# Seven edits at the stage boundaries of a two-layer encoder trunk: conditioning row, decay tables, order of matmul parts, output in quarters

**Profile.** How to read it: one execution, slowest core, us unless ns; L and a number is a source line. 1 busy time by engine, 2 the same in 40 slices (tenths; PEclk the granted TensorE clock), 3 DMA queues, 4 the chain that set the end, 5 groups by cost and what they waited for, 6 DMA issues and landing times.

```text
span 1088.7 us, 13246 instructions
## 1 busy us (share of the span) xinstructions
PE 1032.8 (95%) x5124; PEld 857.1 (79%) x5124; DVE 902.4 (83%) x886; ACT 653.9 (60%) x544; POOL 147.1 (14%) x100
## 2 busy tenths in 40 slices
PE   1889999998999999999989999999989999999997
PEld 1888886685888888888868898989678888888885
DVE  6788878868989989899986688686879998898986
ACT  4543246444777777777765453344657776777774
POOL 0686003000000000001003244412000000000100
PEclk9999999999999999999999999999999999999999
DMA  9947888781899989999975764747449999899992
GB/s 373 418 170 316 327 333 336 289 338 39 297 365 354 393 332 365 378 362 375 420 269 219 320 265 180 307 156 308 157 175 368 350 396 355 322 390 374 373 375 90
DMA packets 48144, 335.53 MB, mean 308 GB/s; under 512 B 5450, under 2 KB 5706, under 8 KB 8656
## 3 DMA queue, kind: packets, MB, share of 16 engines
q1 hardware_dynamic: 46640, 329.90, 77.8%
q0 software_dynamic: 576, 1.60, 0.7%
q10 hardware_dynamic: 864, 3.15, 0.7%
HBM read 330.93 MB, written 4.19 MB: 308 GB/s over the span
## 4 chain that ended last, share of the span: by engine, by line
PE 77%; DVE 9%; DMA 4%; ACT 4%; POOL 3%; issue 2%; SPq 0%; DVEq 0%; ACTq 0%; POOLq 0%
PE ps L654 32%; PE ps L413 18%; PE ps L678 13%; PE ps L477 8%; DVE w_low L302 3%; DMA ring<-stream_dram 3%; ACT w_high L294 2%; DVE ring L1194 2%; PE ps L585 2%; DMA area<-decay_dist_dram 1%; PE ps L663 1%; POOL scratch L1128 1%; POOL xn L1127 1%; PE ps L802 1%; POOL xn L1130 1%
## 5 line engine op out<-in xcount | busy, mean ns | idle before, releaser
L302 DVE TENSOR_TENSOR w_low<-ring,w_high 128x2048 fp32r<-128x2048 f32 x260 | 602.8, 2325 | 112.6 <-ACT w_high L294 110.3
L294 ACT CAST w_high<-ring 128x2048 fp32r<-128x2048 f32 x260 | 496.4, 1912 | 215.3 <-DMA ring<-stream_dram 56.0
L654 PE MATMUL ps<-w_high,h_high 128*128 128x512 f32 x512 | 161.1, 396 | 3.4 <-DVE h_low L1537 3.4
L654 PE MATMUL ps<-w_low,h_high 128*128 128x512 f32 x512 | 158.3, 391 | 0.0
L654 PE MATMUL ps<-w_high,h_low 128*128 128x512 f32 x512 | 157.9, 390 | 0.0
L654 PEld LDWEIGHTS ps<-w_high,h_low 128*128 128x128 f32 x512 | 96.1, 188 | 20.7
L654 PEld LDWEIGHTS ps<-w_low,h_high 128*128 128x128 f32 x512 | 96.1, 188 | 20.6
L654 PEld LDWEIGHTS ps<-w_high,h_high 128*128 128x128 f32 x512 | 93.3, 188 | 21.4 <-DVE h_low L1537 3.8
L477 PE MATMUL ps<-h_high,w_high 128*128 128x256 f32 x304 | 87.0, 286 | 4.4 <-DVE w_low L302 3.1
L1149 POOL DMA_INDIRECT x<-y_kept_dram,back_i x4 | 10.8, 2694 | 586.8 <-DMA y_kept_dram<-scratch 586.2
L477 PE MATMUL ps<-h_low,w_high 128*128 128x256 f32 x304 | 86.8, 285 | 0.0
(11 more groups left out here) (214 smaller groups left out, 1346.0 us busy)
## 6 DMA issues: line engine op xcount, KB each, us to landing
ring<-stream_dram SPq DMA_DIRECT2D x308, 1024.0 KB, 7.2
y_kept_dram<-scratch ACTq DMA_DIRECT2D x6, 512.0 KB, 8.4
rows<-gate_bias_dram SPq DMA_DIRECT2D x4, 512.0 KB, 9.2
x<-x_dram SPq DMA_DIRECT2D x1, 1024.0 KB, 10.9
out_dram<-xn SPq DMA_DIRECT2D x2, 512.0 KB, 2.7
c_row<-c_row_dram SPq DMA_DIRECT2D x1, 512.0 KB, 4.5
area<-decay_dist_dram SPq DMA_DIRECT2D x1, 512.0 KB, 14.1
rows<-final_g_dram SPq DMA_DIRECT2D x1, 512.0 KB, 4.1
```

Of the source, the lines that this page charges most:

```text
L294: act.copy(w_high[:, m % SPLIT], ring[:, n % RING]).then_inc(high_ready, 1)
L302: dve.tensor_tensor(w_low[:, m % SPLIT], ring[:, n % RING], w_high[:, m % SPLIT].bitcast(F32), ALU.subtract).then_inc(low_ready, 1)
L654: last = pe.matmul(ps[:, 2 * (e % 2) + h, :], a[:, k, (g % 2) * P:(g % 2 + 1) * P], w[:, m % SPLIT, kc, h * 512:(h + 1) * 512], start=(k = ...
```

**Old kernel.**

| what | value |
|---|---|
| time, median of 3 runs | 1090.01 us (1089.83 to 1092.29) |
| profiled execution, its own time | 1090.53 us |
| its span | 1088.7 us |
| busy share of TensorE (PE), VectorE, ScalarE, GpSimd | 95%, 83%, 60%, 14% |
| share of the chain that ended last: PE, VectorE, DMA, ScalarE, GpSimd | 77%, 9%, 4%, 4%, 3% |
| mean granted TensorE clock | 0.994 |
| memory traffic | 308 GB/s over the span |

**Reference program.**

```python
def reference(x, c, ...):
    c_act = jax.nn.silu(c)
    for i in range(DEPTH):                      # 2
        mod = c_act @ w_ada[i] + b_ada[i]
        sh1, sc1, g1, sh2, sc2, g2 = [m[:, None, :] for m in jnp.split(mod, 6, axis=-1)]
        h = _rmsnorm(x, norm_g[i, 0]) * (1 + sc1) + sh1
        y = _retention_mixer(h, ...) if i == 0 else _gmlp_mixer(h, ...)
        x = x + g1 * y
        h = _rmsnorm(x, norm_g[i, 1]) * (1 + sc2) + sh2
        x = x + g2 * _grouped_moe(h, router_w, router_b, w_gate_up[i], w_down[i])
    return _rmsnorm(x, final_g)

def _retention_causal(q, k, v, log_gamma, include_diag):
    ...
    decay = jnp.where(mask[None], jnp.exp(log_gamma[:, None, None] * jnp.where(mask, diff, 0.0)[None]), 0.0)
    scores = jnp.einsum('bhncd,bhnmd->bhncm', qc, kc) * decay[None, :, None]
    ...
```

**Modification.** Seven edits. (1) The conditioning row is loaded once, spread over the partitions by two matmuls into PSUM, and activated from there. (2) The decay of a head is the product of two exponentials: ScalarE takes both straight from the distances with the scale log gamma, and GpSimd does one multiplication instead of two scalings and an addition. (3) All four granules of retention group 0 run high parts of the activations first, not the first granule alone. (4) In the experts' preamble there are nine filler matmuls instead of five, the low part of token tile 0 is formed ahead of `h_of`, and two small constants ahead of `add_output(0)`. (5) Behind the gather, high and low parts are made half by half, and the first up granule runs its high parts before it waits for the low ones. (6) In the gMLP output one low split stands before the work on the next piece. (7) The final norm and the store go by halves of a tile.

```diff
             sp.dma_start(small[:, :], small_in).then_inc(small_s, 16)
-            sp.dma_start(c_row[:, :], c_in.to_broadcast([P, D])).then_inc(c_row_s, 16)
+            sp.dma_start(c_row[0:1, :], c_in).then_inc(c_row_s, 16)
             load(0)
...
             for t in range(TT):
-                sp.wait_ge(out_ready, t + 1)
-                sp.dma_start(out[t * P:(t + 1) * P, :], xn[:, t, :]).then_inc(stored, 16)
-            sp.wait_ge(stored, 16 * TT)
+                for h in range(2):
+                    sp.wait_ge(out_ready, 2 * t + h + 1)
+                    sp.dma_start(out[t * P:(t + 1) * P, h * 512:(h + 1) * 512], xn[:, t, h * 512:(h + 1) * 512]).then_inc(stored, 16)
+            sp.wait_ge(stored, 2 * 16 * TT)
...
+                k0 = 2 * m
                 pe.wait_ge(high_ready, m + 1)
...
                         if w is w_high:
-                            pe.wait_ge(h_high_s, kc + 1)
+                            pe.wait_ge(h_high_s, k0 + kc + 1)
                         for cc in range(8):
                             pe.matmul(ps[:, cc // 2, (cc % 2) * SEQ:(cc % 2 + 1) * SEQ],
-                                      w[:, m % SPLIT, kc, cc * P:(cc + 1) * P], h_high[:, kc, :],
-                                      start=(kc == 0 and w is w_high and cc % 2 == 0), stop=False, skip_group_check=True)
-                pe.wait_ge(h_low_s, 1)
+                                      w[:, m % SPLIT, kc, cc * P:(cc + 1) * P], h_high[:, k0 + kc, :],
+                                      start=(m == 0 and kc == 0 and w is w_high and cc % 2 == 0), stop=False,
+                                      skip_group_check=True)
+                pe.wait_ge(h_low_s, m + 1)
                 for kc in range(2):
...
                         ins = pe.matmul(ps[:, cc // 2, (cc % 2) * SEQ:(cc % 2 + 1) * SEQ],
-                                        w_high[:, m % SPLIT, kc, cc * P:(cc + 1) * P], h_low[:, kc, :],
+                                        w_high[:, m % SPLIT, kc, cc * P:(cc + 1) * P], h_low[:, k0 + kc, :],
                                         start=False, stop=False, skip_group_check=True)
...
             pe.wait_ge(set_up, 1)
+            pe.wait_ge(c_row_s, 16)
+            for h in range(2):
+                last = pe.matmul(ps[:, h, :], ones[0:1, :], c_row[0:1, h * 512:(h + 1) * 512], start=True, stop=True)
+            last.then_inc(c_row_spread, 1)
             pe.wait_ge(const_s, 16)
...
                     m = 4 * i + j
-                    if i == 0:
-                        if j:
-                            pe.wait_ge(h_low_s, j + 1)
                     if j == 3:
...
                                 last.then_inc(scores_done, 1)
-                    if m == 0:
+                    if i == 0:
                         last = dense_cols_first(m)
...
                 stage = 2 * layer + 1
-                keep_going(7, 5)
+                keep_going(7, 9)
                 turn_xn(stage)
...
                 def group(g, first, last_group=False):
+                    def up_first():
+                        for kc in range(2):
+                            for w in (w_high, w_low):
+                                if kc == 0:
+                                    pe.wait_ge(high_ready if w is w_high else low_ready, m0 + 1)
+                                for h in range(2):
+                                    pe.matmul(ps[:, h, :], h_high[:, kc, 0:P], w[:, m0 % SPLIT, kc, h * 512:(h + 1) * 512],
+                                              start=(kc == 0 and w is w_high), stop=False)
+                        pe.wait_ge(hg_low, 2 * GROUPS * layer + 1)
+                        for kc in range(2):
+                            for h in range(2):
+                                last = pe.matmul(ps[:, h, :], h_low[:, kc, 0:P], w_high[:, m0 % SPLIT, kc, h * 512:(h + 1) * 512],
+                                                 start=False, stop=False)
+                        last.then_inc(w_used, 1)
...
                         if kind == "up":
-                            if s in (0, 2):
-                                pe.wait_ge(hg_low, 2 * (GROUPS * layer + g) + 1 + s // 2)
-                            if s == 4 and first:
-                                pe.wait_ge(banks_free, 2 * layer + 1)
-                            up(e, j, s)
+                            if first and s == 0:
+                                pe.wait_ge(hg_high, 2 * GROUPS * layer + 1)
+                                up_first()
+                            else:
+                                if s in (0, 2):
+                                    pe.wait_ge(hg_low, 2 * (GROUPS * layer + g) + 1 + s // 2)
+                                if s == 4 and first:
+                                    pe.wait_ge(banks_free, 2 * layer + 1)
+                                up(e, j, s)
                         else:
...
-            act.wait_ge(c_row_s, 16)
-            act.activation(c_row[:, :], c_row[:, :], ACT.Silu).then_inc(c_row_ready, 1)
             act.wait_ge(small_s, 16)
             act.activation(c_act[:, :], small_of("c"), ACT.Silu).then_inc(c_ready, 1)
+            act.wait_ge(c_row_spread, 1)
+            act.activation(c_row[:, :].rearrange("p (b n) -> p b n", b=2), ps[:, 0:2, :], ACT.Silu).then_inc(c_row_ready, 1)
             act.wait_ge(c_ready, 1)
...
                         step(m + LEAD)
-                    if i == 0 and j < HEADS:
-                        act.wait_ge(dist_ready, j + 1)
-                        act.activation(prob[:, j, :], prob[:, j, :], ACT.Exp).then_inc(decay_ready, 1)
+                    if i == 0:
+                        if j == 0:
+                            act.wait_ge(decay_s, 16)
+                            act.wait_ge(lg_ready, 3)
+                            act.wait_ge(xn_turned, 4)
+                        if j >= 2:
+                            act.wait_ge(decay_ready, j - 1)
+                        act.activation(prob[:, j, :], dist[:, 0, :], ACT.Exp, scale=lg[:, 5, j:j + 1])
+                        act.activation(scratch[:, j % 2, :], dist[:, 1, :], ACT.Exp, scale=lg[:, 5, HEADS + j:HEADS + j + 1])\
+                           .then_inc(dist_ready, 1)
                 if i < 2:
...
-                def gathered_high(g):
+                def gathered_high(g, halves=(0, 1)):
                     two = slice((g % 2) * P, (g % 2 + 1) * P)
-                    for half in range(2):
+                    for half in halves:
                         if g % 2 == 0:
...
                 modulate((0, 1), 0).then_inc(gathered_act, 1)
+                gathered_high(0, (0,))
                 act.wait_ge(gather_done, 8 * layer + 3)
                 modulate((4, 5), 2).then_inc(gathered_act, 1)
-                gathered_high(0)
+                gathered_high(0, (1,))
                 group(0, True)
...
-            pool.wait_ge(decay_s, 16)
-            pool.wait_ge(lg_ready, 3)
-            pool.wait_ge(xn_turned, 4)
-            back = scratch[:, 0, :]
             for h in range(HEADS):
-                pool.tensor_scalar(prob[:, h, :], dist[:, 0, :], lg[:, 5, h:h + 1], None, ALU.mult).then_inc(pool_chain, 1)
-                pool.tensor_scalar(back, dist[:, 1, :], lg[:, 5, HEADS + h:HEADS + h + 1], None, ALU.mult).then_inc(pool_chain, 1)
-                pool.wait_ge(pool_chain, 2 * h + 2)
-                pool.tensor_tensor(prob[:, h, :], prob[:, h, :], back, ALU.add).then_inc(dist_ready, 1)
                 pool.wait_ge(dist_ready, h + 1)
+                pool.tensor_tensor(prob[:, h, :], prob[:, h, :], scratch[:, h % 2, :], ALU.mult).then_inc(decay_ready, 1)
...
                     piece_down(kp + 2)
-            add_output(0, GATE_ROW[0, G1])
             by_place = over_f[:, 12:16]
...
             link(dve.tensor_scalar(back_base[:, :], iota[:, 0:GROUPS - 1], float(P), -NOWHERE, ALU.mult, ALU.add))
+            add_output(0, GATE_ROW[0, G1])
             SC, BI = 15, 14
...
                     store_gate(11, 4)
-                h_of(stage, h_moe, False)
-                for t in range(TT):
+                def low_tokens(t):
                     dve.wait_ge(xn_high_s, TT * layer + t + 1)
                     dve.tensor_tensor(xn_low[:, t, :], xn[:, t, :], xn_high[:, t, :].bitcast(F32), ALU.subtract).then_inc(xn_low_s, 1)
+                low_tokens(0)
+                h_of(stage, h_moe, False)
+                low_tokens(1)
                 split_low(dve, m0 + LEAD - 1)
...
                 modulate((2, 3), 1).then_inc(gathered_dve, 1)
+                gathered_low(0, (0,))
                 dve.wait_ge(gather_done, 8 * layer + 4)
                 modulate((6, 7), 3).then_inc(gathered_dve, 1)
-                gathered_low(0)
+                gathered_low(0, (1,))
                 find_gates()
...
                         take(0, {0: (2, 3), 1: (4, 5)}.get(kp, ()))
+                    if i == 2 and kp == 0:
+                        step(mixer_m("out", 1, 3) + LEAD)
```

(10 more changed lines are left out.)

**Estimate beforehand.** TensorE, busy 95% of the span, was taken as the bound, so only its removed idle pays: 5.8 + 2.2 + 1.0 + 0.3 = 9.3 us off 1090.0 gives 1080.7; predicted 1081 us, between 1077.5 and 1086.

**After the run.** The edit hardly moved the run time (-0.23%).

Both kernels were timed in 20 runs each. Before: 1091.24 us median (1087.94 to 1093.81). Changed: 1088.48 us median (1086.01 to 1091.6). The ratio is 0.9977, with a 95% interval of 0.9969 to 0.9985: faster by 0.23%, 2.5 us, where 9.3 were forecast and at least 4 were inside the range. The profiled execution took 1089.67 us, span 1087.9.

A forecast was written before the change was run, and what follows sets the result against it.

The forecast's parts named there:

- The start: Kernel start, up to retention: removing two TensorE waits and lightening the conditioning row's transfers was to save 5.8 us together.
- two waits of TensorE: At the start: the 3.1 us wait for the low split and the 1.3 us wait for h_low were to go.
- lighter transfers: At the start: the conditioning row drops 0.5 MB of transfers, bringing the first granules forward by 1.4 us.
- The way to the other side: Weight stream (73 to 200 us) takes back the start's gain, delayed splits behind the gather cost more: about 1089.5 us; no own chance.
- The moved low split: gMLP output: the low split placed ahead of the next piece was to give nothing.
- Low part of the tokens: Experts' preamble: forming it earlier gains at most the 0.5 us until the router's scores arrive, 1.0 for both layers.
- High parts first behind the gather: Behind each gather: TensorE's 1.69 us wait for h_low goes, a third-granule wait remains; 1.1 us per layer, 2.2 in all.
- The store: End of the kernel: splitting the store shortens the last transfer by an estimated 0.3 us.

**Why the forecast of 9.3 us came down to 2.5.**

**Main cause.** The start gained more than was forecast and kept it. Two things took most of it back later: a low split (VectorE's forming of the low part of a weight granule) moved ahead of a piece of activations in the gMLP output, which the forecast had put at nothing, and the new place of TensorE's code, which was not in the forecast. The three edits of the start alone made the kernel 7.3 us faster (ratio 0.9933, 0.9914 to 0.9952), while all seven made it 2.5 us faster (0.9977). The moved split alone made the kernel before 2.9 us slower (1.0027, 1.0014 to 1.004), and undone in the changed kernel it gave 3.4 us back (0.9946). Moving the code alone, by 24 instructions in a branch that never runs, made the kernel before 3.3 us slower (1.003, 1.0017 to 1.0044).

**The start, forecast 5.8 us.** The forecast added two waits of TensorE and 1.4 us of lighter transfers. It was right in mechanism and lacked a term. GpSimd's passes for the decay left the chain, both waits went (3.1 and 1.3 us), and the first low split came 1.3 us earlier. That came from the lighter transfers alone: the activated row itself was ready later, at 7.7 us instead of 6.8, since its four matmuls took 3.75 us. The slot held by GpSimd's late addition came free 7.6 us sooner (58.48 instead of 66.05 us), not ten. The lead, that is how much earlier the same event comes than in the kernel before, was 7.1 us when retention group 2 began (79.31 instead of 86.43 us). The term that was missing is the clock. The forecast held that a boundary pays only by the idle time removed; but behind the 3.1 us wait the kernel before ran at a granted clock of 0.50 from 75 to 78 us, and 96 matmuls took 13.25 us instead of 11.52. Against these 1.7 us stand 0.4 that the changed kernel lost in its first 48 dense matmuls (6.50 us instead of 6.08, granted clock 0.51 from 28 to 34 us); 4.4 + 1.3 + 1.7 - 0.4 is 7.0. Part of this is chance: in the trace of the kernel before with its code moved the same wait took 1.7 us, and its 96 matmuls 11.78.

**The way to the other side, 1089.5 us.** The forecast's rival came within 1.0 us of the 1088.48 measured, but by other causes. It had the weight stream take the start's gain back. Yet between 130 and 214 us the lead stayed at 6.6 to 7.2 us, although the chain had a stretch there in which it was as good as gone (one weight transfer, which began 4.8 us earlier, ended only 0.7 us earlier). So lead that seemed lost in this queue was not; the start of the next stage tells. The delayed splits behind the gather, its other half, cost VectorE 0.5 and 0.8 us.

**The moved low split, forecast nothing.** This is the step that failed worst. It was put at nothing without a reason, though as work on VectorE the two orders are equal. But VectorE takes its instructions in order, and the split needs ScalarE's high part, which is made while VectorE would have done the piece. Behind the edit VectorE stood 2.09 us for ScalarE, and TensorE waited 3.1 us for the piece's low part instead of 1.2. In the changed kernel TensorE's lead fell by 3.7 us there: 1.9 by the wait, the rest at a granted clock of 0.50 from 761 to 764 us. With the split moved alone the clock stayed at 1.00, and TensorE lost 2.1 us. VectorE's timeline in the kernel before, read for when each instruction's input is ready, would have shown the wait.

**The place of the code, not in the forecast.** At the end of each expert layer TensorE jumps over the branch for overfull groups. In the changed kernel, behind the jump, it executed 16 transposes and then stood 2.24 us for nothing that the profile shows, until code requested at 548.78 us had come. The edits had put 12 more matmuls (with their weight loads) ahead of that place, four of the row and eight fillers, so the edge of a 16,384-byte piece of code fell right behind the transposes. All three kernels with the edge there had the idle (2.2 us, 2.7 with the split undone, 2.0 in the kernel before with its code moved), the kernel before had 0.01 us, and the kernel with the split undone and its code moved elsewhere had none. The Trainium skill, page "Runtime: NRT & Kernel Launch", section "Instruction fetch mechanics", says that code comes in blocks of 16 KiB, that the next one is fetched while the current one is executed, and that a taken branch whose target is outside the two blocks held waits for the target's block. The size in the trace agrees. But here the block behind the one jumped to was requested 6.6 us after the first and only 0.13 us before TensorE had run out of work, and the 2.24 us of idle fell on it; the measurement decides.

**Low part of the tokens, forecast 0.5 us per layer.** The low part of token tile 0 was moved ahead of the modulation of the tokens (`h_of`). Sized wrong in both. In layer 0 the lead grew from 6.87 to 8.20 us, 1.3 us, because VectorE had 1.31 us of idle in front of `h_of` and the router's scores were not the limit. In layer 1 it gave nothing: there the addition of the gate row already fills that gap, so that VectorE is busy throughout, and from the norm of tile 1 to the low split behind it took 5.94 us after and 5.95 before. Nine filler matmuls instead of five cost nothing in layer 1: with five there the kernel took the same time (0.9923 and 0.9925).

**High parts first behind the gather, forecast 1.1 us per layer.** The wait for h_low (1.69 us) went, and the wait for the third granule's low part was foreseen, but at 0.6 us; it is 1.2. Making high and low parts by halves puts VectorE behind ScalarE twice:

```profile
260.15 0.69 DVE L1565 TENSOR_TENSOR h_low<-area,h_high 128x512 fp32r<-128x512 f32 x1 [0.74 <-ACT h_high L995]
260.75 0.99 DVE L1555 TENSOR_SCALAR area<-ps,mod 128x256 f32<-128x256 f32 x2
262.49 0.69 DVE L1565 TENSOR_TENSOR h_low<-area,h_high 128x512 fp32r<-128x512 f32 x1 [0.74 <-ACT h_high L995]
```

so VectorE reached that low split 0.5 us later relative to the one before it in layer 0 (the lead falls from 8.20 to 7.67 us) and 0.8 in layer 1 (1.72 to 0.95). TensorE's gain is 0.4 us in layer 0 (the third granule begins at 267.90 instead of 276.46 us, 8.6 us earlier, where the lead had been 8.2). In layer 1 the first up granules ran into a stretch at 1.2 GHz. The same pair of matmuls took 0.62 us at the upper clock and 1.05 there, and the windows from 804 to 815 us show the granted clock, in the changed kernel and then in the kernel before:

```profile
804.00:815.00 11.00, 10.86 (x43) 8.82 (x44) 8.89 (x12) 6.16 (x6) 0.00 (x0) 0.84 0.85 301
```
```profile
804.00:815.00 11.00, 11.00 (x56) 9.22 (x56) 9.41 (x13) 8.21 (x7) 0.00 (x0) 1.00 0.78 290
```

Ahead of the fall TensorE had stood 1.1 us for w_low at 804 us. All four traces with the early up granule had such a stretch at that place in layer 1, those without it had none there. In layer 0 two of the four had one behind the third granule (both kernels with the split undone and the code moved); there the lead fell by 1.2 and 1.1 us instead of growing by 0.3 to 0.4. That the new wait brings it was not tried by itself. Together the preambles, the gather and the store were to give 3.5 us; with the moved split undone and the code moved away the kernel was at 0.9925, the start alone at 0.9933. That is 0.9 us, and it is within the intervals of both.

**The store, forecast 0.3 us.** Right: a part's transfer took 2.1 us instead of 2.7, and from ScalarE's first squares of the last norm to the end of the span it was 7.22 us (1080.68 to 1087.9) instead of 7.51 (1081.19 to 1088.7).

**What stays open.** The terms measured one by one come to 7.3 + 0.9 - 2.9 - 2.3 to 3.3 = 2.0 to 3.0 us, and 2.5 were measured, but each has an uncertainty of 1 to 2 us, and the 0.9 and the 2.3 both rest on the same kernel (split undone, code moved). The code moved alone cost 3.3 us in the median, while its trace shows 1.95 us of idle; what makes up the rest is open, and the stretches at the lower clock, which come in some executions and not in others, are the likely part of it. Why TensorE asks for the second block of code so late behind a jump was not tried.

**What to carry to other kernels.**

An engine that takes its work in order turns a reordering into a wait when the item moved forward has an input that another engine is still making: look up when each input is ready, not only how much work there is. A gain at one boundary can be taken back at another that the same change touches, so a bundle of edits is to be timed in parts; here three of seven were worth more than all. Where an engine's code has a jump, adding instructions anywhere ahead can move a code edge into its quiet stretch, and an "issue" piece of 2 us right behind a jump was the sign of it here.

**What the runs showed that was not expected.**

- Twenty-four instructions that are never executed cost 3.3 us (1.003, 1.0017 to 1.0044) by where they put the rest of TensorE's code.
- The same VectorE operation, the product xn<-xn,mixture on 128 x 256, took 0.75 us for a pair or 2.95; the long ones ran beside GpSimd's addition into ada_acc (2.4 us). In the kernel before GpSimd's began at 760.00 us and VectorE's pair took 2.95 us from 759.78:

```profile
759.78 2.95 DVE L1696 TENSOR_TENSOR xn<-xn,mixture 128x256 f32<-128x256 f32 x2
...
767.43 0.75 DVE L1696 TENSOR_TENSOR xn<-xn,mixture 128x256 f32<-128x256 f32 x2
```

  Running beside it is not the whole condition: with the split undone GpSimd's addition began 0.23 us behind the pair (755.09 and 754.86 us), in the kernel before 0.22, yet there the pair took 0.76 us and the low part behind it 2.12 instead of 0.69.

- The granted clock fell to 1.2 GHz behind short idles at the stage boundaries, at other boundaries in other runs, and a stretch of it cost TensorE 1.7 us (behind layer 1's gather 36 matmuls took 10.05 us in the changed kernel and 10.04 in the one with the split undone and the code moved, instead of 8.31). The same 2.57 us wait ahead of the gMLP's transposes was followed by such a fall in the changed kernel and by none in the kernel before. It may be part of why the 20 runs of each kernel spread over 5.6 and 5.9 us; that was not followed up.
